# Order of TensorE's work in the HGRN stage of a hybrid diffusion trunk: adaLN row sums ahead of the outputs, decayed keys turned behind them at new pairs

### What does this kernel compute?

```python
def gla_chunkwise(q, log_f, k, v, s0):
    ...
    b = jnp.cumsum(log_f, axis=2)
    b_end = b[:, :, -1]
    q_dec = q * jnp.exp(b)
    k_inv = k * jnp.exp(-b)
    att = jnp.where(mask, jnp.einsum('bnchk,bnshk->bnhcs', q_dec, k_inv), 0.0)
    o_intra = jnp.einsum('bnhcs,bnshv->bnchv', att, v)
    k_end = k * jnp.exp(b_end[:, :, None] - b)
    ds = jnp.einsum('bnchk,bnchv->bnhkv', k_end, v)
    decay = jnp.exp(b_end)
    # step: s <- decay * s + ds, the start state of each chunk is kept
    o_inter = jnp.einsum('bnchk,bnhkv->bnchv', q_dec, s_start)
    return o_intra + o_inter, s_final
```

### What was edited?

Turning the decayed keys becomes a function of its own, `turned_keys`. Inside a pair it still follows the scores; for the first tile of a new pair it now stands between the outputs and the increments. The row sums of adaLN block m+2 stand ahead of the outputs of tile m, directly behind the turn of block m+1; before, they stood behind the increments. Nothing changes in the programs of the other engines, and the work is the same.

```diff
                 ins.then_inc(S("hgrn_scores"), 1)
+
+            def turned_keys(m):
+                p, i = divmod(m, 5)
                 if m:
                     pe.wait_ge(S("hgrn_key_rows"), m)
                 pe.wait_ge(S("hgrn_key_end"), p + 1)
...
             scores(0)
+            turned_keys(0)
             increments(0)
             for m in range(NH_):
                 if m + 1 < NH_:
                     scores(m + 1)
+                    if (m + 1) % 5:
+                        turned_keys(m + 1)
                 if ada_turn_of(m) is not None:
                     ada_turn_pe(pe, *ada_turn_of(m))
+                if m + 2 < NH_:
+                    ada_rows_pe(pe, *LATE[m + 2])
                 outputs(m)
                 if m + 1 < NH_:
+                    if (m + 1) % 5 == 0:
+                        turned_keys(m + 1)
                     increments(m + 1)
-                if m + 2 < NH_:
-                    ada_rows_pe(pe, *LATE[m + 2])
                 if m % 5 == 1 and m > 1:
                     norm(m // 5 - 1)
             norm(3)
```

### What did one profiled run look like?

The page is one execution under the profiler, slowest core; times in us unless marked ns, Lnnn a source line. Parts: engine busy times, 40 slices in busy tenths (PEclk is TensorE's granted clock), DMA queues, the critical chain, the costliest instruction groups (busy, mean ns, idle before and its releaser), DMA issues. The chain is left out here.

```text
span 2390.4 us, 58406 instructions
## 1 busy us (share of the span) xinstructions
PE 2166.8 (91%) x26083; PEld 1856.0 (78%) x26083; DVE 1132.9 (47%) x2062; ACT 826.6 (35%) x1480; POOL 316.5 (13%) x542
## 2 busy tenths in 40 slices
PE   6999878888999999979995888888887989999999
PEld 3678644468999999944884776777776889999998
DVE  3142575445432343163415777777774364224421
ACT  4242453333211121161324555655653242112211
POOL 1000231010000001100001444344342100000000
PEclk8999999889999999979997999999998999999999
DMA  7221219821222222121210000000001222322231
GB/s 268 71 71 38 73 36 321 311 81 53 71 79 81 71 71 76 30 63 70 71 36 10 7 6 9 7 9 9 9 6 40 71 71 71 85 75 71 71 83 50
DMA packets 160741, 167.72 MB, mean 70 GB/s; under 512 B 13788, under 2 KB 117996, under 8 KB 160364
## 3 DMA queue, kind: packets, MB, share of 16 engines
q1 hardware_dynamic: 160492, 164.00, 21.3%
HBM read 160.44 MB, written 3.54 MB: 69 GB/s over the span
## 5 line engine op out<-in xcount | busy, mean ns | idle before, releaser
L168 PE MATMUL psum<-arena 64*64 64x64 f32 (+6 forms) x17072 | 836.5, 247 | 140.0 <-DVE arena L1981 15.9
L168 PEld LDWEIGHTS psum<-arena 64*64 64x64 f32 (+3 forms) x17072 | 666.4, 145 | 352.9 <-issue 159.9
L655 ACT ACTIVATE weights_high<-weights 128x2048 fp32r<-128x2048 f32 x62 | 118.6, 1912 | 335.3 <-PE psum L168 335.3
L168 PE MATMUL psum<-hidden_low,weights_high 128*128 128x320 f32 x1024 | 233.4, 309 | 0.0
L168 PE MATMUL psum<-hidden_high,weights_low 128*128 128x320 f32 x1024 | 233.3, 309 | 0.0
L168 PE MATMUL psum<-hidden_high,weights_high 128*128 128x320 f32 x1024 | 233.3, 309 | 0.0
L168 PE MATMUL psum<-norm_low,weights_high 128*128 128x320 f32 x992 | 226.6, 310 | 0.0
L168 PE MATMUL psum<-norm_high,weights_high 128*128 128x320 f32 x992 | 226.5, 310 | 0.0
L168 PE MATMUL psum<-norm_high,weights_low 128*128 128x320 f32 x992 | 226.5, 310 | 0.0
L718 DVE SCALAR_TENSOR_TENSOR arena<-psum,ada,arena 128x320 f32<-128x320 f32 (+2 forms) x96 | 36.3, 434 | 314.9 <-PE psum L168 314.9
L168 PEld LDWEIGHTS psum<-hidden_high,weights_low 128*128 128x128 f32 x1024 | 171.3, 188 | 0.0
(11 more groups left out here) (213 smaller groups left out, 2838.2 us busy)
## 6 DMA issues: line engine op xcount, KB each, us to landing
weights<-in_mlp_w SPq DMA_DIRECT2D x64, 1024.0 KB, 5.8
arena<-in_ada_w SPq DMA_DIRECT2D x24, 2048.0 KB, 9.2
arena<-in_ab_w_in SPq DMA_DIRECT2D x6, 2048.0 KB, 7.8
arena<-in_ab_w_out SPq DMA_DIRECT2D x2, 2048.0 KB, 10.8
arena<-in_rwkv_wv SPq DMA_DIRECT2D x2, 2048.0 KB, 8.7
arena<-in_rwkv_wr SPq DMA_DIRECT2D x2, 2048.0 KB, 7.9
arena<-in_rwkv_wk SPq DMA_DIRECT2D x2, 2048.0 KB, 8.0
arena<-in_rwkv_wo SPq DMA_DIRECT2D x2, 2048.0 KB, 8.8
```

Of the source, the lines that this page charges most:

```text
L168: return nc.tensor.matmul(out, lhsT, rhs, start=start, stop=stop, skip_group_check=shared)
L655: A.activation(WHI[:, g % 2, :], WRAW[:, g % 2, :], ACT.Copy).then_inc(S("mlp_weights_high"), 1)
```

### What were the times without the change?

| | |
|---|---|
| median of 3 runs | 2386.77 us (2383.92 to 2390.48) |
| the profiled execution | 2392.38 us, span 2390.4 us |
| PE busy | 2166.8 us (91%) |
| PE weight loads busy | 1856.0 us (78%) |
| DVE busy | 1132.9 us (47%) |
| ACT busy | 826.6 us (35%) |
| POOL busy | 316.5 us (13%) |

### What happened to the run time?

The edit cost 0.87% of the run time.

The changed kernel takes 2408.69 us (median of 4 runs, 2406.2 to 2409.3) against 2386.9 us (2383.92 to 2390.48): the ratio is 1.0087, 95% interval 1.0075 to 1.0099, so it is slower by 0.87%, some 22 us.

What follows compares the result with a forecast made beforehand. TensorE's program order in the HGRN stage, beside the weight block stream, was taken to set the time: 5 + 4.9 + 4.4 + 3.9 - 6.6 = +11.6 us, giving 2398 us, range 2385 to 2411.

Steps and rivals of the forecast that it cites:

- The row sums will wait for the reduction: In the HGRN loop, behind each ada turn: row sums wait for VectorE; ordinary 5 us, scan 4.9, gate step 4.4.
- The GpSimd wait goes: At new pairs, TensorE's 1.93 us wait for GpSimd's decayed keys is removed, behind row sums and outputs.
- the lost filler: At three new pairs, row sums no longer fill the time of VectorE's key scaling; each costs 1.3 us, 3.9 together.
- Block waits shrink by up to 6.6 us: In the HGRN stage, TensorE's waits for weight blocks, 7.6 us in all, shrink in return by up to 6.6 us.
- The norm product as cover for the scan: Where a scan follows the states, the reduction wait is 2.5 us once, but 1.2 us twice behind the norm product.
- The granted clock: In the HGRN stage, more idle time may also lower TensorE's granted clock; no size was given.

### Why was the prediction right on the direction and forecast half the size?

**The main cause.** The row sums of the block two ahead, put in front of the outputs, made the kernel 22 us slower (2386.9 to 2408.69 us, ratio 1.0087). With that part of the change alone, the decayed keys of new pairs turned in their old place, it took 2409.77 us; with only these keys moved behind the outputs, 2381.12 us. It works in two ways, each shown by its own pair of runs.

- **A wait for one PSUM bank.** The turned ada block and the next row sums share a bank. Directly behind the turn, the row sums wait until VectorE has reduced the block, and that reduction stands behind states, sometimes a scan or a gate step, and the mask: 17.8 us of waits in 19 places, against one of 2.4 us before. With the turned block in a bank of its own and the waits that this needs, the time fell from 2408.69 to 2394.4 us: the 17.8 us were gone, and some 8 us of other waits came in their place, 3.2 of them for blocks. The Trainium skill, "PSUM — Partial Sum Buffer", section "PSUM bank collisions raise a hardware error", asks to guard PSUM by bank and quadrant, or simply by bank, with semaphores, and not by address. No run here left that guard out; with the own bank, the trace has no wait for the reduction.
- **A filler taken from where VectorE is waited for.** Once in each pair from the second the norm product stands behind the increments and needs the states that VectorE makes of them; at new pairs the scores stand there and need the scaled keys. The row sums (1.92 us) covered the first wait and part of the second. Ahead of the outputs they don't: 8.8 us of waits for the key scaling at three new pairs (2.7 before) and 5.8 us for the states (1.4 before). With the own bank and the keys moved as in the change in both kernels, row sums ahead of the outputs took 2394.4 us and behind the increments 2382.1 us. The stage shows 9.0 of these 12 us; the rest isn't placed.

The steps of the prediction, one by one:

- **"The row sums will wait for the reduction": right, and near in size.** It was read from one place ahead of the loop, where a turn is directly followed by row sums and 2.38 us are lost. The estimates by kind were 0.5 us for an ordinary tile, 2.5 with a scan and 2.2 with the gate step, 15.8 us with the new pairs; the trace has mostly 0.81, once 2.64 and twice 2.00, and 15.4 us added in all. For the two scans behind a norm product 1.2 us was forecast, and 0.38 came, because the norm product had waited already.
- **"The GpSimd wait goes": right.** It fell by 5.9 us. At new pairs the forecast was that the lost filler costs more than this: the wait for key scaling grew by 6.1 us (1.9 us at each of three was forecast), ScalarE's copy is waited for 0.47 us each (0.7 forecast), and the reduction 0.38 (0.5 forecast). These four terms, 1.9 + 0.7 + 0.5 - 1.93, make 1.2 us for a new pair and not the 1.3 that went into the forecast; its sum should have read 11.2 us.
- **"Block waits shrink by up to 6.6 us": right in direction.** All 7.6 us went, more than the bound. TensorE became so slow that loads always arrive first; with the own bank, where the stage was 13.1 us shorter, 3.2 us came back.
- **The norm product as cover for the scan: the step that failed.** It was counted as work that shortens a wait. But it has a wait of its own for the states of the increments just issued, which the row sums had hidden: 1.42 us in each of three pairs, 4.3 us, absent from the sum. With the own bank, it was there with the row sums ahead of the outputs and gone with them behind the increments.
- **The granted clock: named, but not counted.** It was said that more idle time may lower it, with no price. TensorE's busy time in the stage rose by 3.5 us for the same work. At a new pair, behind a wait of 2.96 us, a stretch had a granted clock of 0.51, which is the 1.2 GHz level, and the row sums took 3.64 us; they had taken 2.89 before, where the clock was low too, and take 1.92 at full clock. The Trainium skill, "TensorE: Matmul & The Clock Gate", section "What's actually happening", says that idleness throttles the engine to half rate and activity releases it. This trace agrees: the clock was 0.51 behind that wait and back at 1.00 in the 5 us that followed the slow stretch. This cost isn't needed for the loss: with only the row sums moved the busy time was 110.86 us against 110.63, and the kernel lost as much.

The terms without that slip, 11.2 us, with 4.3 and 3.5 us added, make 19.0 us; the stage in the profiled execution grew by 17.4 us. Most of the difference lies in the waits for blocks, for the key copies and for the reduction, which came out lower by 1.0, 0.7 and 0.4 us. The last 4.4 us between the stage and the difference of the medians lie outside what one profile each can place. The direction came out as forecast, by the forecast mechanism. That 2408.69 us still lies inside the range of 2385 to 2411 is owed to its width: it is 11 us above the forecast of 2398, and two causes of that were not in the sum.

**The two parts pull apart.** Moving the keys alone gained 6 us (ratio 0.9973, interval 0.9964 to 0.9983), yet beside the moved row sums the same move gained nothing that can be measured (2408.69 us with it, 2409.77 without). The stage took 158.6 and 158.5 us. A wait of 3 us for VectorE at each new pair stood there in both cases, and while the late keys saved 4.7 us of waiting for GpSimd, longer matmuls (3.3 us more busy time) and ScalarE's copy (1.4 us) took it back. Why those matmuls ran longer with the late keys is read from two traces alone and was not tested.

### What carries over to other kernels?

Before moving a block of work on an engine that runs in program order, list for both places what it waits for and what it hides: the same 1.9 us of row sums hid VectorE's latency in the old place and met a busy PSUM bank in the new one. Check every instruction around the old place for waits that were never seen because the block covered them; the norm product had one. And time the parts of a change alone: here one part gained 6 us and the other lost some 22.

### What did the runs show of the hardware?

The granted clock can be a second cost of short waits. With two waits of 0.79 and 1.93 us at a new pair before the change, behind one of 0.45 us for a block, outputs and row sums that followed ran at a granted clock of 0.50 (1.2 GHz). With only the keys moved, the waits there were 0.94, 0.30, 0.47 and 0.62 us, spread among matmuls, and the clock stayed at 1.00 (2.4 GHz). Over the stage that was 4.6 us less busy time (110.63 to 106.06) beside 2.5 us less idle time: in these two traces, more of the gain is busy time than waits that were removed. What was expected of that kernel before it ran, 2380 to 2387 us reckoned from waits alone, covers its 2381.12 us, but would have put the gain in the wrong place.

The cost isn't in proportion to the waits. Before the change, another new pair had waits of 0.58 and 1.93 us and kept a clock of 1.00. With the turned block in its own bank, waits of 2.95 us at two new pairs were followed by row sums of 3.64 us at the one and 1.92 us at the other. With only the row sums moved, TensorE idled 17.1 us more in the stage and was busy only 0.2 us longer. What decides in the single case was not tested.
